# Norm sums of a decoder trunk as two float32r products of a rounded half and its rest, placed later in TensorE's order

**Profile.** One profiled execution on the slowest core, in us unless ns is written; L12 is line 12 of the kernel. 1 busy time (PEld: TensorE's weight loads), 2 busy tenths in 40 slices (PEclk: granted clock), 3 DMA queues, 4 the chain that ended last, 5 costly groups with the idle time before them and its releaser, 6 DMA issues.

```text
span 3708.1 us, 50113 instructions
## 1 busy us (share of the span) xinstructions
PE 3696.7 (100%) x16718; PEld 3048.3 (82%) x16718; DVE 2565.7 (69%) x4016; ACT 1342.8 (36%) x1803; POOL 1719.0 (46%) x1219
## 2 busy tenths in 40 slices
PE   9999999999999999999999999999999999999999
PEld 7788888888888888888877888888888888888887
DVE  7854658888563388787788546588875734888776
ACT  5543333333333333333454433433333333333333
POOL 2100100788887186676211001008888862766661
PEclk9999999999999999999999999999999999999999
DMA  5432323565666699999345323246666767999992
GB/s 189 162 132 96 99 94 134 145 145 140 160 177 168 234 371 376 353 353 346 136 142 181 119 96 105 84 144 146 145 145 158 179 163 255 372 375 357 353 338 98
DMA packets 348875, 738.20 MB, mean 199 GB/s; under 512 B 105424, under 2 KB 171344, under 8 KB 347472
## 3 DMA queue, kind: packets, MB, share of 16 engines
q1 hardware_dynamic: 105696, 380.68, 29.3%
q10 hardware_dynamic: 124272, 221.36, 16.9%
q0 software_dynamic: 118784, 134.68, 15.6%
HBM read 650.33 MB, written 119.80 MB: 208 GB/s over the span
## 4 chain that ended last, share of the span: by engine, by line
PE 99%; DVE 1%; DMA 0%; ACT 0%; SPq 0%; issue 0%; DVEq 0%
PE banks L1477 66%; PE banks L1751 28%; PE banks L1587 1%; PE banks L1728 1%; PE banks L1680 1%; PE banks L1578 1%; PE banks L1601 0%; PE banks L1571 0%; PE banks L1501 0%; DVE xl L934 0%; DVE hT L1399 0%; PE banks L1682 0%; DMA hT<-in_xT 0%; PE banks L1591 0%; PE banks L1636 0%; DVE lo L922 0%
## 5 line engine op out<-in xcount | busy, mean ns | idle before, releaser
L922 DVE TENSOR_TENSOR lo<-raw,hi 128x1024 fp32r<-128x1024 f32 x719 | 874.5, 1217 | 723.9 <-ACT hi L527 718.0
L1477 PE MATMUL banks<-xh,hi 128*128 128x512 f32 x3272 | 1287.4, 393 | 3.9 <-DVE xl L934 3.8
L1477 PE MATMUL banks<-xl,hi 128*128 128x512 f32 x3272 | 1273.7, 389 | 0.0
L1477 PE MATMUL banks<-xh,lo 128*128 128x512 f32 x3272 | 1272.9, 389 | 0.0
L466 POOL DMA_INDIRECT gate_table<-scat_g,scat_at x512 | 890.5, 1739 | 590.1 <-issue 556.6
L527 ACT ACTIVATE hi<-raw 128x1024 fp32r<-128x1024 f32 x719 | 733.3, 1043 | 169.6 <-DMA raw<-in_stream 123.8
L1477 PEld LDWEIGHTS banks<-xh,hi 128*128 128x128 f32 x3272 | 615.3, 188 | 141.3 <-issue 10.4
L1477 PEld LDWEIGHTS banks<-xh,lo 128*128 128x128 f32 x3272 | 615.0, 188 | 128.4
L1477 PEld LDWEIGHTS banks<-xl,hi 128*128 128x128 f32 x3272 | 615.5, 188 | 127.6 <-issue 5.5
L737 ACT ACTIVATE eo<-banks 128x512 f32<-128x512 f32 x256 | 153.1, 598 | 965.1 <-PE banks L1477 960.7
L1751 PE MATMUL banks<-hi,al 128*128 128x512 f32 x1536 | 472.9, 389 | 0.0
(11 more groups left out here) (251 smaller groups left out, 3102.9 us busy)
## 6 DMA issues: line engine op xcount, KB each, us to landing
raw<-in_stream SPq DMA_DIRECT2D x719, 512.0 KB, 3.5
early<-eo ACTq DMA_DIRECT2D x256, 256.0 KB, 2.1
eb<-early ACTq DMA_DIRECT2D x64, 768.0 KB, 13.4
gate_table<-in_stream ACTq DMA_DIRECT2D x16, 2048.0 KB, 9.2
gb<-gate_table ACTq DMA_DIRECT2D x64, 512.0 KB, 6.9
hot_table<-stage ACTq DMA_DIRECT2D x8, 2048.0 KB, 8.0
gt<-hot_table ACTq DMA_DIRECT2D x64, 256.0 KB, 10.2
gate_table<-scat_g,scat_at POOLq DMA_INDIRECT x512
```

What stands on the lines that cost most here:

```text
L922: dve.tensor_tensor(lo[k % RING][:, 0:w], raw[k % RAW][:, 0:w], hi[k % RING][:, 0:w].bitcast(f32), ALU.subtract).then_inc(lo_split, 1)
L1477: ins = pe.matmul(out_ap, st[slot][:, a:a + P], mv, start=first and i == 0, stop=last and i == 2)
```

**Timings so far.**

- median of 3 runs: 3708.62 us (3708.5 to 3709.56)
- profiled execution, its own time: 3709.85 us
- its span: 3708.1 us
- granted TensorE clock, mean: 0.999
- TensorE busy: 3696.7 us, 100%
- VectorE busy: 2565.7 us, 69%
- ScalarE busy: 1342.8 us, 36%
- GpSimd busy: 1719.0 us, 46%
- TensorE's share of the chain that ended last: 99%

**Task.**

```python
def rmsnorm(x, g):
    xf = x.astype(jnp.float32)
    y = xf * lax.rsqrt(jnp.mean(xf * xf, axis=-1, keepdims=True) + RMS_EPS)
    return (y * g.astype(jnp.float32)).astype(x.dtype)

for i in range(DEPTH):                                   # DEPTH = 2
    xn = rmsnorm(h, norm_mix[i])                         # opening of the layer
    proj = jnp.einsum('bsd,dn->bsn', xn, w_in[i])
    ...                                                  # attention, convolution, pooling, gates
    h = h + jnp.einsum('bsd,de->bse', mixed, w_out[i])
    h = h + peer_ffn(rmsnorm(h, norm_ffn[i]), w_query[i], sub_keys[i], expert_u[i], expert_v[i])
    ple_gate = jax.nn.sigmoid(jnp.einsum('bsd,de->bse', rmsnorm(h, norm_ple[i]), w_ple_gate[i]))
    h = h + ple_gate * jnp.einsum('bsr,rd->bsd', p[i], w_ple_proj[i])
```

**Change tried.** For five of the six norms, all eight squares are now added up into `sqs`: by GpSimd, but the eighth by VectorE at the opening of the second layer. ScalarE rounds the sum to float32r (`sum_h`), GpSimd (VectorE at that opening) subtracts to get its rest (`sum_l`), and TensorE multiplies both by `ones_r`, which holds -1, whence the sign in the root's scale. The products stand further on in TensorE's order: before chunk 4 of the second query tile instead of chunk 7 of the first, before chunk 4 of the second gate tile instead of chunk 7 of the first, and behind chunk 3 instead of chunk 2 of the second layer's opening.

```diff
+    sum_h = sb("sum_h", o_t + 39 * KB, [P, SEQ], f32r)
+    sum_l = sb("sum_l", o_t + 41 * KB, [P, SEQ], f32r)
...
-            def gather_squares(o, chunks=DC - 1):
+            def gather_squares(o, chunks=DC):
...
-                    pool.tensor_tensor(sqs[:, :], sqs[:, :], sq[:, c % 2, :], ALU.add).then_inc(sq_used, 1)
+                    add = pool.tensor_tensor(sqs[:, :], sqs[:, :], sq[:, c % 2, :], ALU.add)
+                    if c == DC - 1:
+                        add.then_inc(sum_ready, 1)
+                    else:
+                        add.then_inc(sq_used, 1)
+
+            def rest_of_sum(n):
+
+                pool.wait_ge(sum_ready, n + 1)
+                pool.wait_ge(sum_hi, n + 1)
+                pool.tensor_tensor(sum_l[:, :], sqs[:, :], sum_h[:, :].bitcast(f32), ALU.subtract).then_inc(sum_lo, 1)
...
                 gather_squares(l * 3 + 1)
+                rest_of_sum(l * 3)
...
                 gather_squares(l * 3 + 2)
+                rest_of_sum(l * 3 + 1)
                 if l < DEPTH - 1:
-                    gather_squares(l * 3 + 3)
+                    gather_squares(l * 3 + 3, DC - 1)
...
             def root(l, k):
-                act.wait_ge(sq_used, 2 + (l * 3 + k) * DC + DC)
-                act.activation(rs[k][:, :], bank[6][:, :], ACT.Sqrt, scale=1.0 / D, bias=vt[:, C_EPS:C_EPS + 1])\
-                   .then_inc(root_ready, 1)
+                if l or k:
+                    act.wait_ge(sums_out, l * 3 + k)
+                else:
+                    act.wait_ge(sq_used, 2 + DC)
+                act.activation(rs[k][:, :], bank[6][:, :], ACT.Sqrt, scale=(-1.0 if l or k else 1.0) / D,
+                               bias=vt[:, C_EPS:C_EPS + 1]).then_inc(root_ready, 1)
+
+            def round_sum(n):
+                act.wait_ge(sum_ready, n + 1)
+                act.activation(sum_h[:, :], sqs[:, :], ACT.Copy).then_inc(sum_hi, 1)
...
                    .then_inc(keys_in, 16)
+                round_sum(l * 3)
                 act.wait_ge(keys_in, l * 16 + 16)
...
                 split(l, N_PT + 2 + AHEAD)
+                round_sum(l * 3 + 1)
                 split(l, N_PT + 3 + AHEAD)
                 root(l, 2)
...
-                    for m in range(DC - 2, DC):
-                        split(l, N_PLE + m + AHEAD)
+                    split(l, N_PLE + DC - 2 + AHEAD)
+                    round_sum(l * 3 + 2)
+                    split(l, N_PLE + DC - 1 + AHEAD)
...
                 link(dve.memset(pw[:, :, 0:16], 0.0), True)
+                if l:
+                    dve.wait_ge(sq_ready, l * 3 * DC + DC)
+                    dve.wait_ge(sq_used, 2 + l * 3 * DC + DC - 1)
+                    dve.tensor_tensor(sqs[:, :], sqs[:, :], sq[:, 1, :], ALU.add).then_inc(sum_ready, 1)
                 split(l, 2)
+                if l:
+                    dve.wait_ge(sum_ready, l * 3)
+                    dve.wait_ge(sum_hi, l * 3)
+                    dve.tensor_tensor(sum_l[:, :], sqs[:, :], sum_h[:, :].bitcast(f32), ALU.subtract).then_inc(sum_lo, 1)
                 split(l, 3)
...
-                    if late is not None and c == DC - 1:
+                    if late is not None and c == 4:
                         last_sums(late)
...
             def last_sums(o):
 
-                pe.wait_ge(sq_used, 2 + o * DC + DC - 1)
-                sums(sqs[:, :], first=True)
-                pe.wait_ge(sq_ready, o * DC + DC)
-                sums(sq[:, 1, :], last=True).then_inc(sq_used, 1)
+                pe.wait_ge(sum_lo, o)
+                pe.matmul(bank[6][:, :], ones_r[:, :], sum_h[:, :], start=True, stop=False, skip_group_check=True)
+                pe.matmul(bank[6][:, :], ones_r[:, :], sum_l[:, :], start=False, stop=True, skip_group_check=True)\
+                  .then_inc(sums_out, 1)
+                pe.sem_inc(sq_used, 1)
...
-                            if c == 2:
+                            if c == 3:
                                 last_sums(l * 3)
...
-                          late=l * 3 + 1 if k == 0 else None, signal=k == HP - 1)
+                          late=l * 3 + 1 if k == 1 else None, signal=k == HP - 1)
...
                         pe.wait_ge(pj_out, (l + 1) * EARLY_PJ)
-                        last_sums(l * 3 + 2)
...
-                    dense(l, N_PLE + m, bank[4 + m % 2][:, :], (xh, xl), signal=m == DC - 1)
+                    dense(l, N_PLE + m, bank[4 + m % 2][:, :], (xh, xl), late=l * 3 + 2 if m == 1 else None, signal=m == DC - 1)
```

More of the change, by code:

```diff
@@ L290, in trunk_kernel @@
         sq_ready, sq_used, root_ready = sem("sq_ready"), sem("sq_used"), sem("root_ready")
+        sum_ready, sum_hi, sum_lo, sums_out = sem("sum_ready"), sem("sum_hi"), sem("sum_lo"), sem("sums_out")
         xn_ready, xh_ready, xl_ready, x_read = sem("xn_ready"), sem("xh_ready"), sem("xl_ready"), sem("x_read")
```

**After the run.** About level: a run takes 0.16% more time than it did.

The kernel after the change took 3714.37 us, median of 18 executions (3712.16 to 3718.26), against 3708.8 us before (18 executions, 3708.04 to 3710.06): a ratio of 1.0016, 95% interval 1.0009 to 1.0022. It is 0.15% slower, and its executions lie much further apart than before.

The account below looks back on a forecast made before the run. TensorE was taken to bound the kernel everywhere the change acts. Query stage -1.0, opening +2.2 and gate projections +2.8 summed to +4.0 us, so 3712.6 us, range 3703.5 to 3716.5.

Parts of the forecast that it names:

- TensorE bounds the kernel: Wherever the change acts, TensorE is busy throughout; products taken off count in full, 1.25 us a place, unless it then waits.
- The query stage keeps only 0.5 us each: Query stage, twice: TensorE would reach the first key product near 471.8 us, the query's rest only at 472.5; 1.0 us kept.
- The opening loses 2.2 us: Second layer's opening: VectorE subtracts only by about 1868.7 us, so TensorE is at 1869.2 instead of 1867.0, 2.2 us lost.
- Each gate projection loses 1.4 us: Per-layer embedding's gate projection, twice: scaling ends near 3672.4 us, so the third tile starts there instead of 3671.00; 2.8 in all.
- a late subtraction: Gate projection: sums move to about 3666.4 us, about 0.4 us more if GpSimd's subtraction is late.
- a slowing of the two engines by each other: GpSimd and VectorE slow each other on the longer chain, so the waits come out at twice their size: about 3718 us.
- a much slower time: Over 0.2% slower, about 3718 us, by waits twice their size or a granted clock falling after one; chance 0.09.
- The clock: The granted clock falls after a wait; named as one way to over 0.2% slower, about 3718 us.

**Why the prediction came out as it did.**

The prediction was 3712.6 us, slightly slower; the time was 3714.37 us against 3708.8 us. The main cause: five pairs of float32 sum products were taken off TensorE, about 1.3 us a pair where nothing else got in the way, but at three of the five places TensorE then stood still, because the sum's rest or the root that hangs on it came late: 3.3 us at the second layer's opening and 2.2 us in each gate projection. With these three places put back and the query stage alone changed, the kernel took 3705.85 us, 2.7 us less than before.

- *TensorE bounds the kernel, so the cheaper products count in full unless a wait follows.* This held. At the query stage the change brought the first key product forward by 1.33 us in layer one and by 1.26 in layer two. The Trainium skill, "FP8 and Floating Point Precision", section "TensorE Precision Notes", says that a true float32 product takes four passes through the array; the trace agrees, with 1.7 us for two of them and 0.45 us for the two float32r ones (467.16 to 467.61 in the last rows of the next point).
- *The query stage keeps only 0.5 us each, since the first query's rest is late.* This step failed: it kept 1.3 us each, and the wait never came. It rested on one row of layer one, where the keys had landed late; VectorE makes the keys' rest first and then the query's (`ql`). ScalarE's timeline before the change, with the issue of the load (ACTq) and the first use of the keys in either layer, and for layer two the query's rest and the first key product:

```profile
461.42 0.35 ACTq L694 DMA_DIRECT2D keyraw<-in_keys  x1
...
467.63 1.92 ACT L697 ACTIVATE keyhl<-keyraw 128x2048 fp32r<-128x2048 f32 x1 [5.06 <-DMA keyraw<-in_keys]
...
2305.15 0.36 ACTq L694 DMA_DIRECT2D keyraw<-in_keys  x1
...
2309.94 1.91 ACT L697 ACTIVATE keyhl<-keyraw 128x2048 fp32r<-128x2048 f32 x1 [3.63 <-DMA keyraw<-in_keys]
...
2314.10 0.68 DVE L1166 TENSOR_TENSOR ql<-banks,qh 128x512 fp32r<-128x512 f32 x1
...
2316.79 0.28 PE L1680 MATMUL banks<-keyhl,qh 128*128 128x256 f32 x1
```

  That is 6.2 us from issue to use in layer one and 4.8 in layer two, and after the change 4.9 and 4.8; of the sixteen such loads in the profiles of all eight kernels the 6.2 us is the only one above 4.9. In layer two the rest was there 2.0 us ahead of the key product even before the change. With the usual landing it is there in time, as the changed kernel shows (VectorE and TensorE, layer one):

```profile
467.16 0.39 PE L1539 MATMUL banks<-sum_h,ones_r 128*128 128x512 f32 x1
...
467.61 0.39 PE L1510 MATMUL banks<-xh,hi 128*128 128x512 f32 x1
...
469.03 0.68 DVE L1199 TENSOR_TENSOR ql<-banks,qh 128x512 fp32r<-128x512 f32 x1
...
470.33 0.28 PE L1714 MATMUL banks<-keyhl,qh 128*128 128x256 f32 x1
```

- *The opening loses 2.2 us, since VectorE adds the last squares, splits a weight and only then subtracts.* This held: 2.3 us ahead of any change of the clock. The split is about 0.5 us of it; the larger part is that VectorE gets to the addition only at 1867.10, 0.8 us after TensorE has run out of products, and that addition, rounding and subtraction (0.69, 0.63 and 0.69 us) come one after the other.
- *Each gate projection loses 1.4 us, since root, reciprocal and scaling end later.* The mechanism held, the size was 2.1 and 2.0 us. The term that was too small is the start of the sums: 0.4 us had been allowed for a late subtraction, which put it at 3666.8 us, and it came at 3667.4 on the clock of the kernel before (3670.95 less the shift of 3.54 that had built up). TensorE waited there for the sum's rest. GpSimd's last addition, beside VectorE's weight splits, had taken 2.09 us where the one before it took 1.56, so a slowing of the two engines by each other, which the prediction named only on the way to a much slower time, made up about 0.5 us here; that is read from the changed kernel's rows, and no run separates it. TensorE, 1.9 us ahead, also reached the second tile 0.3 us before VectorE had its weights' rest, but that did not set the start of the sums. Either half of the change makes the loss: with the old products at the new place TensorE waited 2.1 us for the scaling, and with the new products at the old place it waited 4.3 us for their rest.
- *The clock.* It stood only in the way to a much slower time. In the profiled execution the granted clock fell from 1.00 to 0.50, that is from 2.4 to 1.2 GHz, behind each of the three waits, and products 0.43 instead of 0.23 us apart cost another 1.6 us a time. With the three waits filled by useless products the clock stayed at 1.00 and the median was 3712.83 us, 1.5 us under the changed kernel's and close to the forecast, which had priced no clock. The Trainium skill, "TensorE: Matmul & The Clock Gate", section "HAM oscillation — how this bites in real kernels", tells of a wait for data between bursts of products, behind which the next burst begins at half rate; this trace agrees, with 0.50 behind all three waits.

That the forecast sum came so near the time is in part luck: two errors cancel, as the query stage gave 1.6 us more than allowed and the gate projections took 1.3 us more. The clock's 1.3 to 1.5 us is most of the 1.8 us that are left.

**What to carry to other kernels.**

On a kernel whose bound engine is never idle, a cheaper operation on it is worth its saving only where the next thing it needs has slack; read the slack at each place separately, and from more than one occurrence. A sum that feeds a root, a reciprocal and a scaling is a chain: keep it early, even at a dearer product, rather than add a rounding and a subtraction to it or place it later. Here the gate projections' sums put back in their old form and place brought the changed kernel from 3714.37 to 3709.79 us. After a change that opens waits on TensorE, look at the granted clock behind each.

**What the runs showed of the hardware.**

Waits of 2.2 us were enough for TensorE's clock to fall, but not each time: of the six waits of that kind in three profiled executions (the change, the change with the opening put back, and the change with the old products at the new place in the gate projections) four were followed by a granted clock of 0.50 and two by 1.00. The opening's 3.3 us wait was followed by 0.50 in two profiles of four. This goes with executions of one kernel that lie up to 6.1 us apart where before's lie 2.0 us apart: with the waits filled they lay 1.8 us apart. What decides in a given execution stays open.

VectorE and GpSimd were slower side by side. VectorE's split of a 128x1024 weight tile took 2.30 us beside GpSimd's last addition in the gate projection and 1.23 at the second layer's opening, where GpSimd stood still; in the kernel before, the first split of that gate projection took 2.31 us beside GpSimd's last addition and the next two, with GpSimd done, 1.21 each.
